# Filling and refilling the expert weight slots in finer pieces, and short matmuls in the routing's gaps

## The chip, the cores and the metric

One Trainium2 chip; the kernel runs on one of its cores. The metric is the device time of one execution in microseconds (us), median of three runs. TensorE (PE) multiplies, VectorE (DVE) and ScalarE (ACT) work elementwise, GpSimd (POOL) issues the gathers, and SyncE (SP) issues all other DMA transfers, in the order of its program: a wait in it holds back every transfer behind it.

## The reference, cut to what matters

One layer of an encoder over 512 prompt rows and 64 sample rows of width 1024, all float32. First `x = x + W_out[mixers](RMSNorm(x) @ W_in)`, then a mixture of 32 experts in which every row goes to two of the eight experts of one group, then a last RMSNorm:

```
lc = t @ rc_w + rc_b                      # group: argmax of 4
lf = t @ rf_w + rf_b                      # 2 best of the group's 8 experts
h  = silu(t @ w_gate[e]) * (t @ w_up[e]) * gates[e]
y  = y + h @ w_down[e]
```

Each expert has two 1024x512 matrices (gate and up, 2 MiB each) and one 512x1024 matrix (down, 2 MiB). Together the 32 experts' weights are 192 MiB, nearly all that the kernel reads.

## The kernel before, in words

The work goes in this order: norm and input projection, mixers, output projection (`output`, L1529, two halves of five turns, one per tile of up to 128 rows), router logits and choice, and then one turn per expert (`turn`, L1744 for TensorE, L1335 for VectorE).

An expert's turn takes the first 64 rows that chose it. TensorE transposes them (`transpose_x`, L1652), VectorE scales them into `xT` (`work`, L1218), TensorE multiplies by gate and up in eight k steps (`gate_up`, L1658, four profiled matmul instructions per step), ScalarE and VectorE make `silu(g)*u` (L846, L1296), TensorE transposes that (L1675) and multiplies by down in four c steps (`down`, L1681). Rows are added back into x by one-hot matmuls (L1693) two turns later. The rows of expert 0 are picked by a matmul (`pick_rows`, L1617); those of later experts come by an indirect DMA on GpSimd (L641), three ahead.

Weights lie in three slots (`w1` for gate and up, `wd` for down), expert n in slot n % 3. Slot memory is shared with earlier stages: `w_in`, `w_out` and the mixer output lie in it, so SP's program (L449) fills the slots as those are used up: expert 0 and the first half of expert 2's up at L554 to L556, expert 1's gate and down at L558 and L559 after the first half of the output projection, half of expert 2's down before the last turn ends, and after the last turn (`wo_ps` 2*NT, L578) expert 1's up and expert 2's gate, 4 MiB in four transfers, among the stores of the normalised rows (`store_hn2`). From expert 3 on a slot is refilled as TensorE frees it (L589): half of gate and up when four k steps are done (`half_ps`), the other half after eight (`gu_ps`), down when `down` is done (`dn_ps`). For expert 3 the first half goes in two quarters (L517), the first released by `quarter_ps` after k step 1.

Between the choice of experts and the first expert's product TensorE has little work: `count_early`, `pick_rows(0, EARLY, 1)`, `places_late`, `pick_rows(EARLY, NT, 2)` and `transpose_x` (L1636 to L1639, L1787), each after a step of VectorE or ScalarE. In turn 0 TensorE also makes the lists of rows (`rows_of_places` on `onehot_v`, L1756, inside `gate_up`) and of gates (`onehot_g`, L1765 to L1767, after `gate_up`), and VectorE works out the blocks past the first 64 rows (`blocks_past_first`, `columns_past_first`, L1233 and L1251); turn 1's rows are transposed after turn 0's `down` (L1784). `stay_warm` (L1407) is a matmul whose result nobody reads; it is called at the start only.

Of the kernel before, what the change touches and what calls it, by code (L numbers as in the profile page):

```python
# [28 lines left out]
P = 128  # L29
D = 1024  # L30
KD = D // P
SEQ, DEC = 512, 64
T = SEQ + DEC
NT = 5
# [9 lines left out]
F = 512  # L44
# [72 lines left out]
def build(nc, x_prompt, x_sample, state_conv, state_pool, norm1_g, w_in, conv_w, pool_w, pool_scale,  # L117
# [236 lines left out]
    xg_in = [sem(f"xg_in{s}") for s in range(NSLOT)]  # L354
    w1_first, quarter_ps = sem("w1_first"), sem("quarter_ps")
    w1_last, wd_last, home_last = sem("w1_last"), sem("wd_last"), sem("home_last")
# [90 lines left out]
    with nc.Block() as block:  # L447

        @block.sync  # L449
        def _(sp):  # L450
# [65 lines left out]

            def load_first_quarters(e, s):  # L517

                for i, freed in enumerate((quarter_ps, main["half_ps"])):
                    sp.wait_ge(freed, 1)  # L520
                    k = slice(i * KD // 4, (i + 1) * KD // 4)
                    for a in range(2):
                        sp.dma_start(w1[s][:, a:a + 1, k, :].rearrange("p a k f -> p a (k f)"),
                                     (gate_v, up_v)[a][:, bass.ds(e, 1), k.start * F:k.stop * F]
                                     ).then_inc((w1_first, w1_in[s][0])[i], 16)

# [50 lines left out]
            load_down_half(2, 2, 0)  # L577
            sp.wait_ge(wo_ps, 2 * NT)  # L578
            load_gate_up(1, 1, parts=(1,), halves=(0,))
            store_hn2(3)  # L580
            load_gate_up(1, 1, parts=(1,), halves=(1,))
            load_gate_up(2, 2, parts=(0,))
            store_hn2(4)
# [4 lines left out]

            for n in range(NSLOT, NE):  # L589
                s, done = n % NSLOT, n - NSLOT + 1  # L590
                if n == NSLOT:
                    load_first_quarters(n, s)
                else:
                    sp.wait_ge(main["half_ps"], done)
                    load_gate_up(n, s, halves=(0,))
# [288 lines left out]
        def _(dve):  # L884
# [450 lines left out]
            def turn(n):  # L1335

                p, second = n // 2 - 1, n % 2
                work_h(main, n)
                if p >= 0 and n < NE - 1:
                    add_pair(p, (2, 3)[second])  # L1340
                work_hT(main, n)
                if n == NE - 1:
                    add_pair(p, 3)
                    add_pair(p, 4)
                if p >= 0 and n < NE - 1:
                    add_pair(p, (0, 4)[second])
                if n == 0:
                    dve.wait_ge(idx_ps, 2)
                    nc.vector.tensor_reduce(gate_of[:, 0:NE], ps[:, 6, NE:3 * NE].rearrange("p (c e) -> p e c", c=2), AX.X,
                                            ALU.add)  # L1350
                    blocks_past_first()
                if n < NE - 1:
                    work(main, n + 1)
                if p >= 0 and not second:
                    add_pair(p, 1)
                if n == 0:
                    columns_past_first()
                    dve.wait_ge(rows_in, 16)
# [45 lines left out]
        def _(pe):  # L1404
            mm = nc.tensor.matmul

            def stay_warm(count, x):  # L1407


                for _ in range(count):  # L1410
                    mm(ps[:, 4, :], x[:, 0:P], x[:, 0:512], start=True, stop=True)

# [116 lines left out]
            def output(half, *tiles, between=nothing):  # L1529
# [6 lines left out]
                if turns[-1] >= 4:  # L1536
                    pe.wait_ge(x2_ready, turns[-1] - 3)
                for i, k in enumerate(MIX_ORDER):
                    if turns[0] == 0:
# [3 lines left out]
                    for turn, j in zip(turns, tiles):  # L1543
                        n, t = TOK[j], slice(j * P, j * P + TOK[j])
                        for part, (m, w) in enumerate(((mix_hi[j][:, k, :], wo_hi), (mix_hi[j][:, k, :], wo_lo),
                                                           (mixT_lo[:, k, t], wo_hi))):
                            last = mm(ps[0:n, turn % 4, :], m, w[:, half, k, :], start=(i + part == 0),  # L1547
                                      stop=(i == KD - 1 and part == 2))
                        if i == KD - 1:
                            last.then_inc(wo_ps, 1)  # L1550
                    between(i)

# [83 lines left out]
            count_early()  # L1636
            pick_rows(0, EARLY, 1)
            places_late()
            pick_rows(EARLY, NT, 2)  # L1639

            def rows_of_places(bank, at, width, columns):
# [16 lines left out]
            def gate_up(S, n, s, landed, need, xT=xT, between=nothing):  # L1658
                pe.wait_ge(S["xT_ready"], n + 1)
                for k in range(KD):  # L1660
# [3 lines left out]
                    for h in range(2):  # L1664
                        last = mm(ps[64 * h:64 * h + 64, 1, :], lhs, w1[s][:, :, k, h * (F // 2):(h + 1) * (F // 2)],  # L1665
                                  start=(k == 0), stop=(k == KD - 1))
                    if k == KD // 4 - 1 and S is main and n == 0:
                        last.then_inc(quarter_ps, 1)
                    if k == KD // 2 - 1:
# [10 lines left out]

            def down(S, n, s, landed, need, last_half=None):  # L1681
                pe.wait_ge(S["hexT_ready"], n + 1)
                pe.wait_ge(landed, need)
                for c in range(F // P):
# [3 lines left out]
                    for h in range(2):  # L1688
                        last = mm(ps[64 * h:64 * h + 64, 3, :], lhs, wd[s][:, c, h * 512:(h + 1) * 512],  # L1689
                                  start=(c == 0), stop=(c == F // P - 1))  # L1690
                last.then_inc(S["dn_ps"], 1)

# [51 lines left out]
            def turn(n):  # L1744
# [8 lines left out]
                def first_turn(k):  # L1753
                    if k == 1:
                        pe.wait_ge(rows_ready, 1)
                        rows_of_places(6, 0, NE, onehot_v)  # L1756

                if n == NSLOT:
                    pe.wait_ge(w1_first, 32)
                gate_up(main, n, s, w1_in[s], need,  # L1760
                        between=last_turn if n == NE - 1 else first_turn if n == 0 else nothing)
# [81 lines left out]
```

## Time and profile before

| | us |
|---|---|
| median of 3 runs (693.9 to 694.58) | 694.57 |
| span of the profiled execution, first to last instruction | 692.9 |
| TensorE busy in it | 661.8 (96%) |
| VectorE busy in it | 295.6 (43%) |
| bytes moved by DMA | 229.15 MB |

The profiled execution's own time is its span and about the 1.7 us by which the median is above it. TensorE's busy share is an average of stages with different limits, and a matmul counts as busy however slowly it is fed. The granted clock of TensorE is a share of full speed: 1.00 is its level of 2.4 GHz and 0.50 that of 1.2 GHz. In rows of instructions the first number is the start in us, the second the duration; `x8` is the number of instructions merged into the row.

### The profile page before, as it was taken

The numbers are of one execution on the slowest core, as the hardware profiler recorded it, in microseconds if no ns is written. First come the engines' busy times: TensorE is split into PE (matmuls) and PEld (weight loads), VectorE is DVE, ScalarE is ACT, GpSimd is POOL, SyncE is SP. The second block draws the span as 40 slices with busy tenths as digits, with TensorE's granted clock in tenths as the row PEclk, the third lists the DMA queues.
The fourth block names the chain that finished last, engine by engine and source line by source line (L and its number), as shares of the span: only waits on it lengthen the run. The fifth ranks groups of instructions, "written<-read, shape, count | busy, mean of one in ns | idle before, by whom it ended". The sixth has DMA issues, their size and how long they took to land.

```text
span 692.9 us, 8889 instructions
## 1 busy us (share of the span) xinstructions
PE 661.8 (96%) x3773; PEld 366.5 (53%) x3773; DVE 295.6 (43%) x571; ACT 122.5 (18%) x215; POOL 43.4 (6%) x44
## 2 busy tenths in 40 slices
PE   7999999999998999999999999999999989889995
PEld 4999999887863443443434434434344333334432
DVE  5636228631165633345424433354243433323345
ACT  6522243201561000000100010001000001000005
POOL 2000000000001110001000100010000100000001
PEclk9999999999998999999999999999999999999999
DMA  9950600078459999999999999999999999999963
GB/s 291 341 144 2 243 1 1 1 291 343 157 197 362 405 423 416 420 419 420 417 420 419 421 417 419 420 419 418 420 418 420 419 420 418 419 421 420 420 249 136
DMA packets 45740, 229.15 MB, mean 331 GB/s; under 512 B 8001, under 2 KB 15194, under 8 KB 21636
## 3 DMA queue, kind: packets, MB, share of 16 engines
q1 hardware_dynamic: 43219, 224.00, 80.5%
q0 software_dynamic: 2480, 4.58, 1.8%
q8 instruction: 30, 0.49, 0.3%
q14 instruction: 11, 0.08, 0.0%
HBM read 227.26 MB, written 4.85 MB: 335 GB/s over the span
## 4 chain that ended last, share of the span: by engine, by line
PE 63%; SPq 18%; DMA 13%; DVE 3%; ACT 1%; issue 1%; DVEq 0%
PE ps L1665 18%; PE ps L1475 13%; SPq L532 12%; DMA w<-in_moe_w_up 12%; PE ps L1689 9%; PE ps L1547 8%; PE ps L1704 6%; SPq L538 6%; DMA x_sb<-in_x_prompt 1%; PE ps L1678 1%; PE ps L1574 1%; DVE hexT L1302 1%; PE ps L1628 1%; PE ps L1439 1%; PE ps L1441 1%
## 5 line engine op out<-in xcount | busy, mean ns | idle before, releaser
L1665 PE MATMUL ps<-w,xT 128*64 128x512 f32 x1024 | 228.9, 596 | 11.8 <-DMA w<-in_moe_w_up 10.1
L1665 PEld LDWEIGHTS ps<-w,xT 128*64 128x64 f32 x1024 | 72.8, 137 | 159.9 <-issue 139.6
L894 DVE TENSOR_TENSOR x_sb<-ps,x_sb 128x512 f32<-128x512 f32 (+2 forms) x163 | 106.3, 691 | 51.1 <-PE ps L1547 41.8
L1689 PE MATMUL ps<-wd,hexT 128*64 128x512 f32 x512 | 116.9, 598 | 2.9 <-DVE hexT L1302 0.5
L894 DVE TENSOR_TENSOR hexp<-silu_g,ps 128x256 f32<-128x256 f32 x32 | 13.5, 421 | 190.9 <-ACT silu_g L846 190.9
L1689 PEld LDWEIGHTS ps<-wd,hexT 128*64 128x64 f32 x512 | 33.9, 136 | 65.5 <-issue 55.2
L641 POOL DMA_INDIRECT xg<-hn_rows,idx x31 | 35.9, 1159 | 463.2 <-PE ps L1655 358.1
L1704 PE MATMUL ps<-y_hi,home 64*128 64x512 f32 (+1 forms) x308 | 64.3, 411 | 0.0
L1704 PE MATMUL ps<-y_lo,home 64*128 64x512 f32 (+1 forms) x308 | 61.0, 389 | 0.0
L850 ACT ACTIVATE y_hi<-ps,gate_of 128x512 fp32r<-128x512 f32 x32 | 22.0, 687 | 218.2 <-PE ps L1689 206.9
L846 ACT ACTIVATE silu_g<-ps 128x256 f32<-128x256 f32 x32 | 12.3, 385 | 210.0 <-PE ps L1665 210.0
L1475 PE MATMUL ps<-hT_hi,wi_hi 128*128 128x288 f32 x224 | 48.6, 299 | 0.0
L1475 PE MATMUL ps<-hT_lo,wi_hi 128*128 128x288 f32 x224 | 48.0, 296 | 0.0
L900 DVE SCALAR_TENSOR_TENSOR y_lo<-ps,gate_of,y_hi 128x512 fp32r<-128x512 f32 x32 | 24.0, 751 | 52.4 <-ACT y_hi L850 52.4
L1704 PEld LDWEIGHTS ps<-y_hi,home 64*128 64x128 f32 (+1 forms) x308 | 27.5, 173 | 31.8 <-issue 25.9
L1475 PEld LDWEIGHTS ps<-hT_hi,wi_hi 128*128 128x128 f32 x224 | 36.2, 189 | 0.5
L1475 PEld LDWEIGHTS ps<-hT_lo,wi_hi 128*128 128x128 f32 x224 | 36.1, 189 | 0.0
L1547 PE MATMUL ps<-wo_hi,mixT_lo 128*128 128x512 f32 (+1 forms) x80 | 31.2, 390 | 0.0
L1704 PEld LDWEIGHTS ps<-y_lo,home 64*128 64x128 f32 (+1 forms) x308 | 27.7, 173 | 6.4
L1547 PE MATMUL ps<-wo_hi,mix_whole 128*128 128x512 f32 x64 | 25.5, 399 | 1.2 <-issue 1.2
L1547 PE MATMUL ps<-wo_lo,mix_whole 128*128 128x512 f32 x64 | 24.9, 390 | 0.0
L894 DVE TENSOR_TENSOR xT<-ps,g2p 128x512 f32<-128x512 f32 x32 | 21.7, 677 | 1.4 <-PE ps L1655 1.4
(236 smaller groups left out, 598.3 us busy)
## 6 DMA issues: line engine op xcount, KB each, us to landing
wd<-in_moe_w_down SPq DMA_DIRECT2D x64, 1024.0 KB, 23.6
w<-in_moe_w_gate SPq DMA_DIRECT2D x62, 1024.0 KB, 24.6
w<-in_moe_w_up SPq DMA_DIRECT2D x62, 1024.0 KB, 26.3
wo<-in_w_out SPq DMA_DIRECT2D x2, 2048.0 KB, 10.9
x_sb<-in_x_prompt SPq DMA_DIRECT2D x4, 512.0 KB, 9.0
hn_rows<-hn2p SPq DMA_DIRECT2D x4, 512.0 KB, 3.7
w<-in_moe_w_gate SPq DMA_DIRECT2D x4, 512.0 KB, 12.9
w<-in_moe_w_up SPq DMA_DIRECT2D x4, 512.0 KB, 13.6
```

The costliest lines, as they stand in the source:

```text
L532: sp.dma_start(w1[s][:, a:a + 1, k, :].rearrange("p a k f -> p a (k f)"), (gate_v, up_v)[a][:, bass.ds(e, 1), k.start * F:k.stop * F]).the ...
L538: sp.dma_start(wd[s][:, 2 * half:2 * half + 2, :].rearrange("p (o c) d -> p o (c d)", o=1), down_v[:, bass.ds(e, 1), half, :]).then_inc(se ...
L641: nc.gpsimd.indirect_dma_start(out=out, out_offset=None, in_=hn2_rows, in_offset=bass.IndirectOffsetOnAxis(ap=at, axis=0), bounds_check=2 ...
L846: nc.scalar.activation(silu_g[:], ps[:, 1, 0:F // 2], ACT.Silu).then_inc(S["silu_ready"], 1)
L850: nc.scalar.activation(y_hi[buf][:], ps[:, 3, :], ACT.Copy, scale=gate).then_inc(S["hi_ready"], 1)
L894: return nc.vector.tensor_tensor(out, a, b, op)
L900: return nc.vector.scalar_tensor_tensor(out, a, s, b, op0, op1)
L1475: last = mm(ps[:, pair(n) + bank, 0:b - a], w, h[:, k, a:b], start=(k + part == 0), stop=(k == KD - 1 and part == 2))
L1547: last = mm(ps[0:n, turn % 4, :], m, w[:, half, k, :], start=(i + part == 0), stop=(i == KD - 1 and part == 2))
L1665: last = mm(ps[64 * h:64 * h + 64, 1, :], lhs, w1[s][:, :, k, h * (F // 2):(h + 1) * (F // 2)], start=(k == 0), stop=(k == KD - 1))
L1689: last = mm(ps[64 * h:64 * h + 64, 3, :], lhs, wd[s][:, c, h * 512:(h + 1) * 512], start=(c == 0), stop=(c == F // P - 1))
L1704: last = mm(ps[0:n, banks[h], :], home[buf][r, t], y[buf][r, :], start=(i == 0 and not residual), stop=(i == len(steps) - 1))
```

## The change

On SP, three things. The 4 MiB of expert 1's up and expert 2's gate are loaded in eight transfers of two k rows each, and three quarters of them are released during the last turn of the output projection (that turn now takes its k in natural order and raises `wo_read` after its steps 1, 3 and 5). Expert 3 is loaded in pieces: k row 0, row 1, rows 2 and 3, 4 and 5, 6 and 7, each when that step of turn 0 is done, then down by halves, the first released after two of the four c steps of turn 0's `down`. Turns 1, 2 and 3 on TensorE wait on the semaphores of these pieces.

On TensorE, four calls of `stay_warm` of 256 columns stand after `pick_rows(0, EARLY, 1)`, after `places_late`, after `pick_rows(EARLY, NT, 2)` and after the first `transpose_x`. In turn 0 the transposes for turn 1 move from behind `down` into its middle, and the gates' `rows_of_places` from ahead of `transpose_act` to behind `down`. On VectorE, turn 0 makes the next expert's `xT` before `blocks_past_first`, and takes the gates after it.

```diff
+            def load_first_pieces(e, s):
+                sp.wait_ge(piece_ps, 1)
+                load_rows(e, s, (0, 1), slice(0, 1), w1_first)
+                sp.wait_ge(piece_ps, 2)
+                load_rows(e, s, (0, 1), slice(1, 2), w1_first)
+                sp.wait_ge(main["half_ps"], 1)
+                load_rows(e, s, (0, 1), slice(2, 4), w1_in[s][0])
+                sp.wait_ge(piece_ps, 3)
+                load_rows(e, s, (0, 1), slice(4, 6), w1_first)
+                sp.wait_ge(main["gu_ps"], 1)
+                load_rows(e, s, (0, 1), slice(6, 8), w1_in[s][1])
+                sp.wait_ge(down_half_ps, 1)
+                load_down_half(e, s, 0)
+                sp.wait_ge(main["dn_ps"], 1)
+                load_down_half(e, s, 1)
...
-            sp.wait_ge(wo_ps, 2 * NT)
-            load_gate_up(1, 1, parts=(1,), halves=(0,))
+            for i in range(4):
+                if i < 3:
+                    sp.wait_ge(wo_read, i + 1)
+                else:
+                    sp.wait_ge(wo_ps, 2 * NT)
+                k = slice(i * KD // 4, (i + 1) * KD // 4)
+                for s, a in ((1, 1), (2, 0)):
+                    load_rows(s, s, (a,), k, w1_in[s][i // 2] if i % 2 else w1_early[s])
             store_hn2(3)
-            load_gate_up(1, 1, parts=(1,), halves=(1,))
-            load_gate_up(2, 2, parts=(0,))
             store_hn2(4)
...
+                if n < NE - 1:
+                    work(main, n + 1)
                 if n == 0:
+                    blocks_past_first()
                     dve.wait_ge(idx_ps, 2)
                     nc.vector.tensor_reduce(gate_of[:, 0:NE], ps[:, 6, NE:3 * NE].rearrange("p (c e) -> p e c", c=2), AX.X,
                                             ALU.add)
-                    blocks_past_first()
-                if n < NE - 1:
-                    work(main, n + 1)
...
             pick_rows(0, EARLY, 1)
+            stay_warm(1, cst, 2 * P)
             places_late()
+            stay_warm(1, cst, 2 * P)
             pick_rows(EARLY, NT, 2)
+            stay_warm(1, cst, 2 * P)
...
-                    if k == KD // 4 - 1 and S is main and n == 0:
-                        last.then_inc(quarter_ps, 1)
+                    if k in (0, 1, 5) and S is main and n == 0:
+                        last.then_inc(piece_ps, 1)
...
+                    if c == 1 and S is main and n == 0:
+                        last.then_inc(down_half_ps, 1)
+                        between()
...
-                if n == 0:
-                    pe.wait_ge(gates_ready, 1)
-                    rows_of_places(6, NE, 2 * NE, onehot_g)
...
+                elif n == 0:
+                    down(main, n, s, wd_in[s], need, between=lambda: transpose_x(main, 1, xg_in[1], rows_landed(1)))
+                    pe.wait_ge(gates_ready, 1)
+                    rows_of_places(6, NE, 2 * NE, onehot_g)
                 else:
                     down(main, n, s, wd_in[s], need)
-                if n == 0:
-                    transpose_x(main, 1, xg_in[1], rows_landed(1))
 
             transpose_x(main, 0, rows_taken, 1)
+            stay_warm(1, cst, 2 * P)
```

## Rows read from the trace of the kernel before

**Rows 1.** The page: GB/s in 40 equal slices, and the gathers' queue (packets, MB, share).

```profile
GB/s 291 341 144 2 243 1 1 1 291 343 157 197 362 405 423 416 420 419 420 417 420 419 421 417 419 420 419 418 420 418 420 419 420 418 419 421 420 420 249 136
...
q0 software_dynamic: 2480, 4.58, 1.8%
```

**Rows 2.** Waits of TensorE from 195 us on: total us, times, longest.

```profile
PE ps L1665 <- DMA w<-in_moe_w_up: 10.1, 9, 2.0
```

**Rows 3.** The chain that ended last, in order of time, near the end.

```profile
651.95 3.65 PE ps L1665 x16
```

**Rows 4.** Windows: PE, PEld, DVE, ACT, POOL busy (count), PEclk, DMA share, GB/s.

```profile
190.00:200.00 10.00, 10.00 (x65) 7.85 (x65) 5.24 (x27) 4.80 (x7) 0.00 (x0) 1.00 0.43 158
...
209.00:215.00 6.00, 3.59 (x19) 1.21 (x19) 4.50 (x14) 1.87 (x2) 0.00 (x0) 1.00 1.00 420
215.00:218.00 3.00, 3.00 (x9) 0.59 (x5) 1.24 (x2) 0.00 (x0) 0.00 (x0) 0.51 1.01 422
...
218.00:226.00 8.00, 8.00 (x44) 4.24 (x44) 3.10 (x13) 0.38 (x1) 3.31 (x3) 0.97 0.85 285
```

**Rows 5.** Timeline of TensorE up to the first expert's product.

```profile
209.15 0.20 PE L1611 MATMUL ps<-Mb,tri_b 128*128 128x64 bf16 x1
...
210.37 1.08 PE L1628 MATMUL ps<-hn2p,pick 128*64 128x512 f32 x4 [0.87 <-DVE pick L894]
...
213.14 0.66 PE L1655 MATMUL ps<-cst,xg 128*128 128x128 f32 x4 [0.69 <-ACT xg L842]
...
214.65 3.32 PE L1665 MATMUL ps<-w,xT 128*64 128x512 f32 x8 [0.85 <-DVE xT L894]
```

**Rows 6.** Timeline of TensorE at the start: a matmul of `stay_warm`.

```profile
9.10 1.02 PE L1411 MATMUL ps<-gated 128*128 128x512 f32 x2
```

**Rows 7.** The chain that ended last, turn 0 to the start of turn 1.

```profile
217.97 1.57 PE ps L1647 x10
219.55 5.30 PE ps L1665 x24
224.85 1.35 PE ps L1647 x10
...
227.15 3.65 PE ps L1689 x16
...
232.25 7.09 PE ps L1665 x32
```

**Rows 8.** Timeline of VectorE and GpSimd in turn 0.

```profile
220.80 1.20 POOL L641 DMA_INDIRECT xg<-hn_rows,idx  x1 [104.52 <-DVE idx L897]
...
225.31 0.42 DVE L894 TENSOR_TENSOR hexp<-silu_g,ps 128x256 f32<-128x256 f32 x1 [2.77 <-ACT silu_g L846]
...
227.14 0.41 DVE L894 TENSOR_TENSOR t_j<-ps,cst 128x256 f32<-128x256 f32 x1
...
236.53 0.06 DVE L1266 MEMSET small<- 128x5 f32 x1
```

**Rows 9.** Timeline of SP's DMA issues from 201 us to turn 1.

```profile
201.46 0.43 SPq L565 DMA_DIRECT2D hn_rows<-hn2p  x1
...
218.01 0.33 SPq L523 DMA_DIRECT2D w<-in_moe_w_gate  x1
218.38 0.43 SPq L523 DMA_DIRECT2D w<-in_moe_w_up  x1
...
236.31 0.43 SPq L532 DMA_DIRECT2D w<-in_moe_w_up  x1
```

**Rows 10.** DMA issues by window: 217.5 to 219, 235.5 to 237, 220.5 to 222 us; last number us to landing.

```profile
w<-in_moe_w_gate SPq DMA_DIRECT2D x1, 512.0 KB, 4.2
w<-in_moe_w_up SPq DMA_DIRECT2D x1, 512.0 KB, 5.1
...
w<-in_moe_w_up SPq DMA_DIRECT2D x1, 1024.0 KB, 8.6
...
xg<-hn_rows,idx POOLq DMA_INDIRECT x1, 5.3
```

More of the change, by code:

```diff
@@ L354, in build @@
     xg_in = [sem(f"xg_in{s}") for s in range(NSLOT)]
-    w1_first, quarter_ps = sem("w1_first"), sem("quarter_ps")
+    w1_first, piece_ps, down_half_ps = sem("w1_first"), sem("piece_ps"), sem("down_half_ps")
+    wo_read, w1_early = sem("wo_read"), {1: sem("w1_early1"), 2: sem("w1_early2")}
     w1_last, wd_last, home_last = sem("w1_last"), sem("wd_last"), sem("home_last")
@@ L515, in load_last_quarters, with load_rows @@
                                      (gate_v, up_v)[a][:, bass.ds(e, 1), k.start * F:k.stop * F]).then_inc(landed, 16)
[L517 to L525, printed above, removed]
+            def load_rows(e, s, parts, k, landed):
+                for a in parts:
+                    sp.dma_start(w1[s][:, a:a + 1, k, :].rearrange("p a k f -> p a (k f)"),
+                                 (gate_v, up_v)[a][:, bass.ds(e, 1), k.start * F:k.stop * F]).then_inc(landed, 16)
+            def load_first_pieces(e, s):
[13 more added lines that the diff above has]
+                load_down_half(e, s, 1)
             def load_gate_up(e, s, parts=(0, 1), halves=(0, 1), landed=None):
@@ L587, in _ @@
             sp.dma_start(row_ids[:], consts[:, NKEPT:NCONST]).then_inc(rows_in, 16)
-            for n in range(NSLOT, NE):
+            load_first_pieces(NSLOT, 0)
+            for n in range(NSLOT + 1, NE):
                 s, done = n % NSLOT, n - NSLOT + 1
[L591 to L595, printed above, removed]
+                sp.wait_ge(main["half_ps"], done)
+                load_gate_up(n, s, halves=(0,))
                 sp.wait_ge(main["gu_ps"], done)
@@ L1405, in _, with stay_warm @@
             mm = nc.tensor.matmul
-            def stay_warm(count, x):
+            def stay_warm(count, x, columns=512):
                 for _ in range(count):
-                    mm(ps[:, 4, :], x[:, 0:P], x[:, 0:512], start=True, stop=True)
+                    mm(ps[:, 4, 0:columns], x[:, 0:P], x[:, 0:columns], start=True, stop=True)
             pe.wait_ge(zeroed, 1)
@@ L1537, in output @@
                     pe.wait_ge(x2_ready, turns[-1] - 3)
-                for i, k in enumerate(MIX_ORDER):
+                last_read = turns[-1] == 2 * NT - 1
+                for i, k in enumerate(range(KD) if last_read else MIX_ORDER):
                     if turns[0] == 0:
@@ L1550, in output @@
                             last.then_inc(wo_ps, 1)
+                    if last_read and i in (1, 3, 5):
+                        last.then_inc(wo_read, 1)
                     between(i)
@@ L1679, in transpose_act, with down @@
                 last.then_inc(S["hexT_ps"], 1)
-            def down(S, n, s, landed, need, last_half=None):
+            def down(S, n, s, landed, need, last_half=None, between=nothing):
                 pe.wait_ge(S["hexT_ready"], n + 1)
@@ L1756, in first_turn, with second_turns, turn_of_pieces @@
                         rows_of_places(6, 0, NE, onehot_v)
+                def second_turns(k):
+                    if k == KD // 2 - 1:
+                        pe.wait_ge(w1_early[s], 32)
+                def turn_of_pieces(k):
+                    if k == KD // 2 - 1:
+                        pe.wait_ge(w1_first, 96)
+                if n in (1, 2):
+                    pe.wait_ge(w1_early[s], 16)
                 if n == NSLOT:
-                    pe.wait_ge(w1_first, 32)
-                gate_up(main, n, s, w1_in[s], need,
-                        between=last_turn if n == NE - 1 else first_turn if n == 0 else nothing)
+                    pe.wait_ge(w1_first, 64)
+                special = {0: first_turn, 1: second_turns, 2: second_turns, NSLOT: turn_of_pieces, NE - 1: last_turn}
+                gate_up(main, n, s, w1_in[s], need, between=special.get(n, nothing))
                 if p >= 0 and n < NE - 1:
```

## The prediction, made before the changed kernel ran

> **What bounds the kernel now.** I read the page's line of transfer rates first: from the fifteenth slice to the thirty-eighth the rate stands at 416 to 423 GB/s and never dips [rows 1]. Then TensorE's waits: the only large one is 10.1 us, in nine pieces, for expert weights [rows 2]. Then the chain: the last of these waits ends at 651.95, when the second half of gate and up for expert 30 has landed, and 41 us of fixed work follow to the end of the span at 692.9 [rows 3]. The reader is to see that TensorE, 96% busy, is fed at the pace of one transfer queue. An expert's weights are 6.29 MB, 15.0 us at 419 GB/s, and the gather of its rows adds 0.35 (4.58 MB for 31 gathers [rows 1]).
>
> So the end is set by the moment from which the queue is full without a gap. That moment is found in the windows and SP's issues. From 209 to 218 us the queue is full, at 420 and 422 GB/s, with what was asked for after the output projection; from 218 to 226, while expert 3 is loaded as turn 0 frees its slot, it moves 285 GB/s [rows 4]. The first pair of transfers of expert 4 goes out at 235.94 and 236.31 (the issue ahead of the row's is 0.37 earlier, as in the pair at 218), and the second lands 8.6 us later, at 244.9 [rows 9, 10]. From there on the rate never falls. If that landing comes x earlier, all 27 experts behind it do, and so does the end, as long as the 10.1 us of waits are not used up. The profile's span is 692.9 and the runs' median 694.57, so 1.67 us lie outside the span; I take them as unchanged and subtract the gain from the median.
>
> **The change, part by part.** I follow TensorE from `places_late` to the second expert's product, and then the queue.
>
> *Four short matmuls.* The nearest price is a matmul of 512 columns at the start, two instructions in 1.02 us [rows 6]; 256 columns are half, 0.5 us. The first stands ahead of `places_late`, which before follows its predecessor without idle time [rows 5]: all 0.5 us are on the path, since VectorE's picking waits for it. The other three fall into idle times of 0.87, 0.69 and 0.85 us [rows 5], longer than 0.5, and cost nothing; were that cover gone they would cost 0.5 each. Bounds for the four together: 0, if the predecessor ends sooner than the choice, and 1.2 us if they run at half clock (1.0 for the first, 0.1 to 0.3 over each of the idle times for the others). I take 0.5: the clock is 1.00 from 209 to 215 us [rows 4]. The first product starts at 215.15 instead of 214.65.
>
> *The clock.* From 215 to 218 us the granted clock is 0.51, its level of 1.2 GHz; before it TensorE was busy 3.59 of 6 us at full clock [rows 4]. The first eight instructions of the product take from 214.65 to 217.97, 3.32 us; the other 24 take 5.30, so eight take 1.77 at full clock [rows 5, 7]. The ten list matmuls between them take 1.57, and ten like them 1.35 [rows 7]. If the clock stays up, 1.55 and 0.2 us go. With the short matmuls the same 6 us have some 1.5 more of work in them, 5.1 of 6. Whether that is enough no row shows, so the bounds are 0 and 1.75; I take 1.75, since the stretch then looks more like the one from 190 to 200, busy throughout at clock 1.00 [rows 4], than like itself. The product and its lists take 1.77 + 1.35 + 5.30 = 8.4 us in place of 10.2.
>
> *Turn 0 reordered.* Before, the product's end at 224.85 is followed by the gates' matmuls, and `down` starts at 227.15, 2.3 us later. The activation is ready at 225.73 [rows 8], but its transposes wait until 226.2 behind those matmuls: 0.4 us go. `down` takes 3.65, and the transposes (0.66 for their like [rows 5]) with the wait for `xT` another 1.45, to the second product at 232.25 [rows 7]. After, the transposes stand in the middle of `down`, `xT` is made beside its second half, and 1.35 us of gates' matmuls follow: 5.6 in place of 5.1, 0.5 lost. These cancel within 0.1. The gather for those transposes was issued at 220.80 and landed 5.3 us later [rows 8, 10]; its list comes about 1.2 us sooner, it would land at 225, and the transposes stand at about 227.5: no wait.
>
> *VectorE.* Its block arithmetic from 227.14 to 236.59 [rows 8] holds 1.45 us of waiting for and making `xT`; the other 8.0 us now start when `xT` is ready, about 228.8, and end at 236.8. Two steps for expert 0, its mask and its low part, follow before VectorE can take turn 1's activation, which is due when the second product ends: 2.7 us after the arithmetic before (239.34 against 236.59 [rows 7, 8]), 1.3 us after. Turn 1's list matmuls, priced like the others at 1.35, cover another 1.35. So I cost it at nothing; without that cover, turn 1's `down` is late next.
>
> So the second product starts 0.5 later for the short matmul and 1.75 earlier for the clock, with -0.1 to 0.1 for the order: **1.2 us earlier**, at 231.05, and the release of expert 4's first half moves from 235.94 to about 234.75.
>
> *The queue.* A pair of 512 KB transfers that finds the queue nearly empty lands 5.5 us after its first issue (218.01 to 218.38 + 5.1) [rows 9, 10]. It holds 1.05 MB, 2.5 us; a pair of 1 MB each would need 2.5 us more, 8.0. Before, expert 4's pair needed 9.0 (235.94 to 244.9): 1.0 us of it was work ahead, expert 3's down, released only after `down`, and a gather. After, expert 3 is asked for at (first product + 0.9, 1.8, 5.0, 6.7, 8.4 us) 216 to 224, its down halves at 227.5 and 230. The pair asked for at 220.1 lands at 225.6; 2.5 us per MB after that, and 1.1 for three gathers, bring the rest of gate and up to 231.7, down to 236.7, a fourth gather to 237.1, and expert 4's pair to 242.1. Its own issue plus 8.0 gives 242.75, which is later: the queue no longer delays it, and it lands 2.2 us earlier, 1.2 from TensorE and 1.0 from the backlog that is gone. The bounds are 1.2 (as much backlog as before) and 2.2; with only 0.6 us in hand in a sum of many transfers I take **1.9**.
>
> *Early quarters.* Before, the queue was full until 218 and had moved only 158 GB/s from 190 to 200 us [rows 4]; now 3 MiB of the 4 move in that hole, and it runs dry before the first piece. If the pieces had to wait until 218, expert 3, 6.9 MB with its gathers or 16.4 us, would land between 234.4 and 237.4 (without or with the 3.0 us that the pair above needs beside its bytes), against 237.1 in this sum. So I cost this part at nothing: what hides it is the slow release of turn 0. On SP's queue the store of tile 3, issued at 201.46 [rows 9], now has up to 4.2 MB ahead of it; with all of that still to move it would land 10 to 12 us later, by 213, when VectorE's place lists, which wait for it, get the picked rows that TensorE transposes at 213.14 [rows 5].
>
> Sum: 694.57 - 1.9 = 692.7.
>
> **A rule against it.** The second transfer of the 512 KB pair lands 5.1 us after an issue 0.37 later, 1.27 us after the first: its bytes at 413 GB/s and no fixed cost between them [rows 9, 10]. By the Trainium skill, "DMA: Bandwidth & Descriptors", section "Rules for kernel authors", transfers should be at least 1 MiB, and its fit in "Anatomy of one DMA" gives each a fixed 2 us. The change has eight more transfers, four of them for expert 3; with 2 us each in series its load would end 8 us later and the kernel be some 5 us slower. The row shows the fixed part overlapped, so the sum goes by the row.
>
> **Rivals.** *The clock falls all the same.* For it: nothing shows what keeps it up. Then the second product starts 0.5 us later than before; expert 4's pair, with the queue free, lands at 236.45 + 8.0 = 244.45, 0.5 earlier. Time 694.1, no measurable change. Chance 0.22. It is also the case in which that part of the change does not do what it says.
>
> *VectorE or the gather ends last in turns 0 and 1.* The cover is 1.3 and 1.35 us for two steps; 0.7 us missing would give back 0.7 of the 1.9: 693.4. Chance 0.13.
>
> *Small pieces move slowly, and the kernel is slower.* While expert 3 came in quarters the queue moved 285 GB/s [rows 4]. If that was the pieces' own speed and not their late release, its 4.2 MB of gate and up, now all in pieces, take 14.7 us and not 10: 4.7 us more, and expert 4's pair lands at 242.1 + 4.7 = 246.8, 1.9 later than before: 696.5. It decides from a delay of 2.8 us, below some 330 GB/s. Against it are the pair's landings above. The rule of the Trainium skill points this way. Chance 0.07.
>
> **Chances and range.** About 0.2%, 1.39 us, is what a measurement of this kernel can tell from no change. The forecast has 0.58; its terms run from 1.2 (TensorE's shift alone) to 2.7 (first short matmul free, all of the backlog gone), so most of it, 0.50, is faster by over 1.39. With a few hundredths from the VectorE rival that is 0.54 faster; the clock's rival, the rest of VectorE's and the forecast's low end give 0.39 the same; the slow pieces 0.07. The range goes from 694.57 - 2.9 = 691.7 to the clock's rival with 0.3 us of scatter, 694.7, and leaves out the slower one.
>
> **What would show it.** Right: clock 1.00 from 215 to 218 us; the first eight product instructions in about 1.8 us; the second product at about 231; expert 4's first pair issued near 234.8 and landed within 8 us; waits of TensorE for weights of about 9.5 us. Wrong: clock 0.5 there; a wait of TensorE for `hexT` or a gather in turns 0 and 1; expert 3's pieces landing further apart than their bytes at 419 GB/s; or an end that moves by something else than that landing, which would overturn the queue as the bound.

## The result, and the profile after

Measured beside each other, the changed kernel took 696.41 us (median of 12 executions, 693.36 to 697.17) and the kernel before 694.27 (12, 693.24 to 694.58): ratio 1.0022, 95% interval 1.0013 to 1.0031. The forecast was 692.7, faster, in a range of 691.7 to 694.7. It was wrong in sign and outside its range.

Yet the profiled execution of the changed kernel (693.36 us, span 691.5), the shortest of its twelve, looks nearly as forecast. First TensorE's wait for weights from 195 us on, the row that answers to [rows 2], then its chain through turns 0 and 1, which answers to [rows 7], and the last wait for weights, which answers to [rows 3] (columns: start, duration, line and number of instructions):

```profile
PE ps L1686 <- DMA w<-in_moe_w_up: 9.6, 10, 1.8
```

```profile
208.98 0.63 PE ps L1426 x2
...
214.93 1.94 PE ps L1686 x8
...
218.19 5.32 PE ps L1686 x24
...
225.45 1.94 PE ps L1710 x8
...
227.98 1.87 PE ps L1710 x8
...
231.19 7.02 PE ps L1686 x32
...
650.55 3.65 PE ps L1686 x16
```

The first row is the first short matmul. The first eight product instructions take 1.94 us instead of 3.32, `down` stands in two halves with the transposes between them, and the second product starts at 231.19; the forecast said 231.05. The windows show why, with the columns of [rows 4]:

```profile
209.00:215.00 6.00, 5.28 (x25) 2.24 (x27) 3.83 (x11) 1.87 (x2) 0.00 (x0) 1.00 0.75 304
215.00:218.00 3.00, 3.00 (x18) 1.59 (x18) 1.52 (x2) 0.00 (x0) 0.00 (x0) 1.00 0.30 68
```

The clock is 1.00 from 215 to 218 where it was 0.51, and the queue, full before, has run dry (68 GB/s). Last the issue and landing of expert 4's first pair, which answer to [rows 9, 10] (last number of the second fence: us from issue to landing):

```profile
234.81 0.33 SPq L545 DMA_DIRECT2D w<-in_moe_w_gate  x1
235.19 1.12 SPq L545 DMA_DIRECT2D w<-in_moe_w_up  x1
```

```profile
w<-in_moe_w_gate SPq DMA_DIRECT2D x1, 1024.0 KB, 6.4
w<-in_moe_w_up SPq DMA_DIRECT2D x1, 1024.0 KB, 8.5
```

Issued at 234.81 (forecast 234.75), the pair lands at 235.19 + 8.5 = 243.7 (forecast 242.75; before 244.9), and the span ends 1.4 us earlier than the one read for the forecast. So two things had to be explained: why the other executions do not show this gain, and what the longer ones are.

### The profile page after: what moved, and what is told of

Its sections match the earlier page's. It is cut to its first block, busy times and chain, and to the rows that moved or that the text cites. A ratio compares the mean times of both kernels' runs of the same rounds, so it can differ in the third digit from the quotient of the medians.

```text
span 691.5 us, 8916 instructions
## 1 busy us (share of the span) xinstructions
PE 662.9 (96%) x3781; PEld 367.4 (53%) x3781; DVE 295.8 (43%) x571; ACT 122.3 (18%) x215; POOL 42.1 (6%) x44
## 4 chain that ended last, share of the span: by engine, by line
PE 62%; SPq 24%; DMA 9%; DVE 3%; ACT 1%; issue 1%; DVEq 0%
PE ps L1686 17%; SPq L545 16%; PE ps L1490 13%; PE ps L1710 9%; PE ps L1563 8%; SPq L551 8%; DMA w<-in_moe_w_up 8%; PE ps L1728 6%; PE ps L1592 1%; PE ps L1699 1%; DVE hexT L1317 1%; PE ps L1646 1%; PE ps L1454 1%; PE ps L1456 1%; PE ps L1455 1%
```

## The experiments

### The whole change again, and three of its parts undone

Theory A was that the long executions of the changed kernel come from falls of the clock, theory B that they come from the transfers. In the same series of executions the kernel before took 695.91 us (31, 694.67 to 699.25).

The change as it is. 

> The changed kernel again, unaltered. Its twelve runs lie between 693.4 and 697.2 us, those of before between 693.2 and 694.6, and its profiled execution (693.4) went by the forecast. Theory A (clock): the long runs are executions in which the clock falls at other moments than in the profile; a long one shows the first product at clock 0.5 or a further stretch at 0.5, and TensorE later by 2 to 4 us at the second product. Theory B (transfers): a long run has the second product at about 231 us as before, but the weights land later, and TensorE's waits for weights are 12 us or more instead of 9.6. Both expect a spread of some 3 us again.

Measured: 694.75 us (10 executions), ratio 0.998 [0.9967, 0.9993]; first landing of expert 4 at 243.9. The sign is the other one than above, and both intervals exclude 1. The ten executions spread over 1.4 us, where both theories expected some 3: the long executions did not come in this series, so the three runs that follow can't tell A from B.

Without the four short matmuls (this line goes in four places):

```diff
-            stay_warm(1, cst, 2 * P)
```

> The four short matmuls left out, all else as changed. Theory A (the short matmuls shift work against the clock's falls and make the long runs): the spread falls back to that of before, about 1 us, and the median to 693 to 694.5. Theory B (the transfers make them): the spread of some 3 us stays and the median is near 696. The first product at half clock costs 1.5 us on TensorE, the first short matmul's 0.6 us come back.

Measured: 694.58 us, 0.9977 [0.9958, 0.9995]. The profiled execution's windows, and the product's first row of its chain:

```profile
209.00:215.00 6.00, 3.59 (x19) 1.21 (x19) 4.51 (x14) 1.87 (x2) 0.00 (x0) 1.00 0.78 317
215.00:218.00 3.00, 3.00 (x20) 1.62 (x18) 1.33 (x2) 0.00 (x0) 0.00 (x0) 1.00 0.32 88
```

```profile
214.74 1.94 PE ps L1683 x8
```

TensorE is busy for 3.59 of 6 us, exactly as in [rows 4], and yet the clock stays at 1.00. From 205 to 209 us the clock is 1.00 too, where the profile read for the forecast has 0.60. What TensorE did from 209 to 215 doesn't decide by itself whether the clock falls after it.

The quarters of the slots released only after the output projection's last turn:

```diff
+            sp.wait_ge(wo_ps, 2 * NT)
             for i in range(4):
-                if i < 3:
-                    sp.wait_ge(wo_read, i + 1)
-                else:
-                    sp.wait_ge(wo_ps, 2 * NT)
+                if i == 1:
+                    store_hn2(3)
...
-            store_hn2(3)
```

> The eight transfers of 512 KB for experts 1 and 2 all wait for the end of the last output turn, as before; the rest as changed. Theory B1 (the early quarters do it): median 693 to 694, spread about 1 us. Theory A or B2 (pieces of expert 3): the spread of 3 us stays. Forecast's own sum: no change in the short runs, since the release of turn 0 hides the early transfers.

Measured: 694.61 us, 0.9989 [0.9979, 0.9999]; no difference from the whole change.

Expert 3 loaded in large pieces as before:

```diff
-                load_rows(e, s, (0, 1), slice(0, 1), w1_first)
...
-                load_rows(e, s, (0, 1), slice(1, 2), w1_first)
+                load_rows(e, s, (0, 1), slice(0, 2), w1_first)
...
-                load_rows(e, s, (0, 1), slice(4, 6), w1_first)
...
-                load_rows(e, s, (0, 1), slice(6, 8), w1_in[s][1])
-                sp.wait_ge(down_half_ps, 1)
+                load_rows(e, s, (0, 1), slice(4, 8), w1_in[s][1])
+                sp.wait_ge(main["dn_ps"], 1)
                 load_down_half(e, s, 0)
-                sp.wait_ge(main["dn_ps"], 1)
```

> Expert 3 is refilled as before: k rows 0 and 1 together, 2 and 3, then 4 to 7, then down whole after its last matmul; early quarters, short matmuls and the new order stay. Theory B2 (small pieces of expert 3 upset the transfers): spread about 1 us, median 693 to 694.5. Theory A or B1: the spread of 3 us stays, median near 696.

Measured: 696.17 us, 1.0000 [0.9984, 1.0015]. Issue and landing of expert 4's first pair:

```profile
235.36 0.33 SPq L540 DMA_DIRECT2D w<-in_moe_w_gate  x1
235.74 1.54 SPq L540 DMA_DIRECT2D w<-in_moe_w_up  x1
```

```profile
w<-in_moe_w_gate SPq DMA_DIRECT2D x1, 1024.0 KB, 7.8
w<-in_moe_w_up SPq DMA_DIRECT2D x1, 1024.0 KB, 10.1
```

It lands at 245.8, 1.9 us after that of the whole change, but this profiled execution took 696.87 us, longer than the median of its own kernel; two profiles further down that load expert 3 in the same large pieces land the pair at 244.5 and 244.7. In this series the pieces are the one part whose absence shows in the median, by 1.4 us; the two intervals overlap, and the next series does not repeat it. The kernel is no slower without the other two.

### Is it the slowest of 16 engines, and the instruction loads?

The trace also records when each of the 16 DMA engines reports its share of a transfer. Between the first and the last of these reports of one pair lie 3.9 to 5.3 us at expert 4's first pair and 9.6 to 11.7 at expert 30's, in every run but the one below with more instructions. By the Trainium skill, "DMA: Bandwidth & Descriptors", section "Why a DMA increments its semaphore by 16 and not by 1", the engines finish independently and the data is there only when all have counted; the trace agrees. Theory C made of this: a pair waits for the slowest engine, and 16 KB loads of instructions (queue q8 of the profile page, 30 packets) set single engines back. Theory D: the change slows the stream itself. The kernel before took 694.76 us (29, 693.58 to 698.34) here.

> The changed kernel once more, unchanged, against the kernel before, with more executions. Theory C (a pair lands when the slowest of the 16 DMA engines is done, and each load of instructions, a 16 KB packet of about 1 us, sets one engine back): the first pair of expert 4 lands at 243.6 to 244.2 us as in the two profiles so far, the end stands 442.1 to 442.6 us and the growth of the engines' spread behind it, and the median is 1.0 to 1.5 us below that of the kernel before on the same chip, with single executions of both kernels lying 3 to 4 us apart. Theory D (the change itself makes the stream behind it slower): the median is equal to or above that of the kernel before, the first pair lands at 243.6 to 244.2 all the same, and the remainder is over 443.

Measured: 697.26 us (12, 694.74 to 698.46), 1.0022 [1.0005, 1.0038]. Twelve executions lie in two groups, 694.7 to 695.7 and 697.2 to 698.5; the profiled one is of the shorter. Its remainder, the span less the first landing and the growth of the spread, is 442.5 (693.6, 245.0 and 6.1), so the mark by which D differed, over 443, did not come. C missed the median, which was to be below that of the kernel before, and the first landing (243.6 to 244.2). Of the longer group there is no profile.

Pieces and new order alone (the two parts undone above left out together):

> The changed kernel without the four short matmuls and with the eight transfers of the slots' first filling released only after the last turn of the output projection: the pieces of expert 3 and the new order of turn 0 remain. Theory C: as the whole change, since the first two of its parts measured nothing in runs of their own: first pair of expert 4 at 243.8 to 244.6 us, median within 0.7 us of the whole change. Theory D, if the part that harms the stream is one of the two left out: 1 us or more below the whole change.

Measured: 696.02 us, 1.0014 [0.9995, 1.0033]; first landing 243.65. That is 1.2 us below the whole change, where C expected no more than 0.7 and D 1 or more; with executions 4 us apart it decides nothing. Six executions with a mean granted clock of 0.994 or more have a median of 694.67 us, six with 0.989 to 0.992 one of 696.7.

The new order of turn 0 alone, with expert 3 loaded and all transfers released as before (the first filling stays in eight transfers):

> Only the new order of turn 0 on TensorE and VectorE; the transfers of the kernel before, no short matmuls. Theory C: the second product starts at 231 to 232.5 us, as far as the clock allows, but expert 3's down waits for the whole of turn 0's down, so that the first pair of expert 4 lands at 245 to 246 us, 1 to 2 us later than in the whole change; median that of the kernel before to within 1 us. Theory D: the stream behind it as in the kernel before, remainder 442.2.

Measured: 695.40 us, 1.0007 [0.9992, 1.0023]; first landing 244.5 (C expected 245 to 246) with the second product at 231.63. It is 0.6 us ahead of pieces and order together, so the 1.4 us for the pieces above are not repeated.

The change, and idle work for GpSimd, for its instruction loads alone:

```diff
...
                 gather(xg[:, s, :], idx[:, n:n + 1], xg_in[s])
+                if n > NSLOT:
+                    if n > NSLOT + 1:
+                        pool.wait_ge(pad_step, n - NSLOT - 1)
+                    for i in range(224):
+                        last = nc.gpsimd.memset(pad[:, i:i + 1], 0)
+                    last.then_inc(pad_step, 1)
```

> The changed kernel, and on GpSimd 224 memsets of one byte per partition after each gather from expert 4 on, which nothing waits for: 6272 more instructions, 401 KB of program, about 24 more packets of 16 KB on the instruction queue beside the 30 of now. Theory C: each sets one of the 16 DMA engines back by about 1.1 us; on average 24 x 1.1 / 16 = 1.7 us per engine, and the slowest more than that, so the end stands 450 to 453 us behind the first landing of expert 4 (447.9 to 448.7 so far), and the time is 2 to 4 us above the changed kernel's on the same chip. Theory D (the scatter has nothing to do with instruction loads): the time is that of the changed kernel within 0.7 us.

Measured: 725.25 us (724.14 to 726.35), 1.0427 [1.0401, 1.0454]. Theory C's direction, ten times its size. From the page, the instruction queues; then the rates in 40 slices of the stretch from 245 to 682 us; then TensorE's wait for weights:

```profile
q8 instruction: 30, 0.49, 0.3%
q14 instruction: 60, 0.48, 0.2%
```

```profile
GB/s 319 419 423 418 416 420 417 418 418 419 417 422 416 420 417 418 419 416 417 422 414 407 421 411 406 364 418 366 423 334 410 358 421 369 416 372 421 377 408 293
```

```profile
PE ps L1695 <- DMA w<-in_moe_w_up: 27.7, 19, 3.6
```

The new instructions went to q14, which has 60 packets instead of 11. For the first half of the stretch the rate is still 419 GB/s, and yet the pairs land ever later. The 32 reports of the pair that landed at 485.6 us (16 engines, two transfers), each as us ahead of the last, worked out from the trace:

```
24.2 24.2 22.8 21.8 21.8 21.7 21.7 21.4 21.2 21.1 20.8 20.7 20.7 20.7 20.6 20.3
20.0 19.9 19.2 19.2 18.6 18.3 18.3 17.9 17.9 17.8 17.6 17.6 17.2 17.1  2.3  0.0
```

Thirty of them are in 17 us or more ahead of the last two. Two reports are one engine's share of the pair: it seems that one engine is late and all wait for it. The landing of expert 30 came 30.4 us later behind the first one than in the changed kernel (437.8 against 407.4), 0.62 for each of the 49 packets. That these packets did it, and not something else that the memsets do, is argued and not shown: the memsets write to all partitions, and one engine alone is late. I had spread the packets over 16 engines.

### More profiles of both kernels

The shortest answer was to profile the kernel before again. Theory E: longer executions have one more stretch at half clock ahead of the stream.

> The changed kernel, one more profile, to see what a long execution (697 to 698 us) is made of beside a short one (694 to 695.5). Theory C (instruction loads): the end stands 442.1 to 442.6 us and the growth of the engines' spread behind the first landing of expert 4; in a long execution the growth is 8 to 9 us where it was 5.8 to 6.4. Theory E (clock): the growth is 6 to 6.5 and the first landing is 245.5 to 247 instead of 243.7, because one more stretch of 3.4 us at 0.50 of the clock lies between 200 and 243 us, or the 41.0 us behind the last landing grow.

> The kernel before, one more profile. Theory C: remainder 442.1 to 442.6 and the growth of the spread; first landing of expert 4 at 244.9 to 245.5. Theory E: an execution above 695 us has its first landing after 246, with a stretch at 0.50 of the clock ahead of it, and growth of the spread as in a short one.

The third and fourth of this set repeat them:

> As the first look at the changed kernel: if this execution is 2 us or more longer or shorter than that one, theory C puts the difference into the growth of the engines' spread, theory E into the first landing or the 41.0 us behind the last.

> As the first look at the kernel before: the difference between the two executions is in the growth of the spread (theory C) or in the first landing or the tail (theory E).

Measured: changed 694.40 and 694.69 us, before 694.45 and 693.73, one execution each. No long one among them; but the kernel before, in its 694.45 us, has no fall at 215. Its windows and chain:

```profile
209.00:215.00 6.00, 4.05 (x21) 1.16 (x17) 4.23 (x16) 1.67 (x2) 0.00 (x0) 1.00 1.00 416
215.00:218.00 3.00, 2.54 (x14) 1.16 (x15) 2.05 (x3) 0.20 (x1) 0.00 (x0) 1.00 1.02 427
```

```profile
215.46 1.94 PE ps L1665 x8
...
231.41 7.09 PE ps L1665 x32
```

The row of 3.32 us that the forecast rests on [rows 5, 7] is 1.94 here, and the second product starts at 231.41, without any change. Four more profiles, in a series where the kernel before took 695.75 us (27, 693.8 to 698.4):

> The changed kernel, one more profile. Its executions lie at 693.4 to 695.7 us or at 696.3 to 698.5 us; all profiles so far are of the first kind. Theory C (instruction loads set single DMA engines back): an execution of the second kind has the same first landing of expert 4 (243.7 to 245.0) and a spread of the engines that grows by 8 us or more. Theory E (clock): its first landing is 1.5 to 3 us later, with one or two more stretches of 3.4 us at 0.50 between 200 and 243 us, and the spread grows by 5.4 to 6.5 us as in the others.

> Pieces and order alone, one more profile: its executions alternated between 694.0 to 694.8 us at a mean clock of 0.994 to 0.995 and 695.7 to 699.4 us at 0.989 to 0.992. Theory E: an execution at 0.992 or below has a stretch at 0.50 in turn 0, and a second product that starts at 232 us or later. Theory C: the second product at 231 to 231.5 in both kinds.

> The changed kernel, a fourth look, with the same expectations as the third: a longer execution has its time either in a later first landing of expert 4 (theory E) or in a spread that grows by 8 us or more (theory C).

> The order alone, one more profile: theory E puts an execution above 696 us down to a stretch at 0.50 in turn 0 or in the routing, theory C to a spread that grows by 8 us or more.

Measured: the change 694.45 us, 0.9982 [0.9967, 0.9997], and 694.67, 0.9989 [0.9978, 1.0]; pieces and order 693.97, 0.9978 [0.9962, 0.9995]; order alone 694.71, 0.9986 [0.9974, 0.9999]. Every variant is ahead here, where each was level or behind in the section above. The last wait's end, in order alone and in pieces and order:

```profile
650.92 3.65 PE ps L1676 x16
```

```profile
651.40 3.65 PE ps L1681 x16
```

Last the kernel before against itself, its text unchanged:

> The kernel before, a third look of its own; in the last series its executions were the longer ones (693.8 to 698.4 us at a mean clock of 0.987 to 0.997). Theory E: an execution above 696 us has its first landing of expert 4 after 246 us, with a stretch at 0.50 between 200 and 243 us, and a spread that grows by 5 to 6.5 us. Theory C: first landing at 244.0 to 245.0 and a spread that grows by 8 us or more.

> The kernel before, a fourth look, with the same expectations: a longer execution has its time either in a later first landing of expert 4 (theory E) or in a spread that grows by 8 us or more (theory C); an execution of 694 to 695 us with no stretch at 0.50 at 215 us lands expert 4's first pair at 244.0 to 244.3, one with such a stretch at 244.9 or later.

Measured: 694.30 us, 0.999 [0.9971, 1.001], and 694.94, 0.998 [0.9963, 0.9998], against 695.78 (15) for the same kernel. So a ratio of 0.998 whose interval excludes 1 comes out where nothing differs. The second of these two profiles has the fall again:

```profile
215.00:218.00 3.00, 3.00 (x9) 0.55 (x5) 1.15 (x2) 0.00 (x0) 0.00 (x0) 0.50 1.01 422
```

```profile
214.56 3.45 PE ps L1665 x8
...
232.16 7.09 PE ps L1665 x32
```

By the last expectation, a profile without the fall was to land expert 4's first pair at 244.0 to 244.3 and one with it at 244.9 or later. They came at 244.48 and 244.64; over all five profiles of the kernel before the means are 244.25 and 244.78, so that the fall is worth 0.5 us there.

All profiles of both kernels, and two of each of two variants, with starts and landings worked out from the traces as above (us; "growth" is that of the engines' spread between the two landings):

```
                  second    first pair   expert 30    growth   clock at
                  product   of expert 4  half 2 lands          215 to 218
before (read)     232.25      244.91       651.90      5.8      0.51
before            231.41      244.19       651.58      6.3      1.00
before            231.26      244.07       650.88      5.4      1.00
before            231.64      244.48       651.20      5.7      1.00
before            232.16      244.64       652.19      6.2      0.50
changed (first)   231.19      243.69       650.51      5.8      1.00
changed           231.34      243.90       651.44      6.4      1.00
changed           231.52      245.01       652.56      6.1      1.00
changed           231.39      244.20       651.55      5.9      1.00
changed           231.95      244.51       651.85      5.9      1.00
changed           231.44      243.76       651.30      6.3      1.00
changed           231.45      243.86       651.36      6.2      1.00
pieces and order  231.50      243.65       651.25      6.4      1.00
pieces and order  231.23      243.70       651.35      6.3      1.00
order alone       231.63      244.47       650.69      5.1      1.00
order alone       231.16      244.71       650.87      4.9      1.00
```

Five profiles of before land expert 30 at 651.55 on average, seven of the changed kernel at 651.51; behind it follow 41.0 us in each. That is no difference. Over the 19 profiles apart from the one with more instructions, the time between the two landings (406.2 to 408.2) goes with the growth of the spread (correlation 0.96): their difference, which is the time from the first report of one pair to the first report of the other, is 401.0 to 401.5 in all. From the mean of the one pair's 32 reports to the mean of the other's it is 405.4 to 405.6. So the stream as a whole runs alike in all of them; what differs is how far behind its slowest engine ends.

**What stays open.** Executions of 696 to 698.5 us fell on the changed kernel in two series and on the kernel before in others, and no profile caught one of either. The one long execution with a profile is that with large pieces (696.87 us). It has no stretch at half clock from 190 to 260 us, where theory E wanted one, and its spread grows by 6.7 us, not by the 8 or more of theory C; its first pair lands at 245.8, later than in any other profile, and why is open. In pieces and order alone they go with a lower mean clock, which is for theory E; elsewhere that tie is mostly weaker. Why the changed kernel had more of them when it was measured first can't be said. No variant was ahead of both kernels in every series either: pieces and order came out at 1.0014 and at 0.9978. That instruction loads make the growth in the plain kernels differ was not shown either, only that with more of them one engine fell behind.

## Why the prediction was wrong

*Short matmuls:* right. The first stands on the path with 0.6 us (forecast 0.5), the others hide. Its upper bound was added up wrong: 1.0 and what is over the idle times, 0.13, 0.31 and 0.15, is 1.6 and not 1.2.

*The clock:* this step failed, and with it most of the sum. It took 1.75 us from a fall at 215 us as if the kernel before always had it. Two of its five profiles have it, three don't, and those reach the second product at 231.26 to 231.64, as the changed kernel does (231.19 to 231.95). The means, 231.74 and 231.47, are 0.3 us apart, not 1.2. The fall costs 1.65 us: from the first product to the second it takes 17.60 us with it and 15.95 without.

In the three without it the stretch at half clock ahead of it began at 203.2 to 203.9 us and not at 204.6 to 204.8, and `places_late` started 0.7 to 1.0 us later (210.03 in the second profile, 209.22 in the one read): part of the cost stayed. By the Trainium skill, "TensorE: Matmul & The Clock Gate", section "Part 1: The HAM clock gate", the gate's check does not start with the kernel, so that one kernel meets it at other places from run to run; these five profiles agree. The cost that stayed stands at the last matmuls of the router's logits, here in the profile read and in the second one:

```profile
203.20 1.12 PE L1574 MATMUL ps<-rw,hn2T 128*64 128x36 f32 x16 [0.59 <-DVE hn2T L1187]
```

```profile
203.12 1.84 PE L1574 MATMUL ps<-rw,hn2T 128*64 128x36 f32 x16 [0.60 <-DVE hn2T L1187]
```

The matmuls of `pick_rows` behind them take as long at half clock (the profile read) as at full clock (the second profile of the changed kernel):

```profile
204.48 3.88 PE L1628 MATMUL ps<-x_sb,pick 128*64 128x512 f32 x8
```

```profile
204.40 3.87 PE L1646 MATMUL ps<-x_sb,pick 128*64 128x512 f32 x8
```

So the falls cost the five profiles of before 0.6 to 1.65 us on this path, 1.1 on average. In the seven of the changed kernel they cost at most 0.15: five have no stretch at half clock there, and two have one from 204.7 and 205.3 us, on `pick_rows`. Why five have none, where all five of before have one, no run shows. The clock gave back 1.1 us, then, and not 1.75, and the first short matmul and the new order took all but 0.3 of it. I had weighed whether the clock would fall after the change, but not whether it always fell before.

Whether the short matmuls keep the clock up stays open. Five profiles without them stay at 1.00 from 215 to 218 us, so they are not needed for it. But none of those five had a fall at 204.6 to 205.3 us; of the profiles that had one, the two of the kernel before, without short matmuls, fall again at 215, and three with them (two of the changed kernel, one with late quarters) don't.

*Turn 0 reordered:* from the product to the second product it takes 16.26 us, against 15.95 in the kernel before at full clock (215.46 to 231.41): 0.3 lost, where the step said none within 0.1. TensorE now waits 0.9 us for the activation, a wait that the gates' matmuls had filled.

*VectorE:* right, no wait of turn 1 for it. The rival of a late VectorE or gather did not come.

*The queue:* this step failed too, in the term for the backlog. The pair asked for at 220.1 was to land 5.5 us later, at 225.6, a price read from a pair that was issued ahead of any gather. It took 7.1 us and landed at 227.2; the second pair of the kernel before (221.46 to 227.86) had taken 6.4. What follows is late by as much or more: expert 3's last piece of up landed 9.5 us after its issue at 223.90, at 233.4 (forecast 231.7), its second half of down at 238.7 (236.7), so hardly before the 239.2 of the profile that I had read. The 2.1 MB of expert 4's pair are 5.0 us at 419 GB/s, and 238.7 + 5.0 is the 243.7 of its landing: it still stood behind expert 3's work. From its first issue it took 8.9 us, where the forecast had 8.0 and the profile read 9.0; on average over all profiles it is 9.0 in both kernels. Of the 0.7 to 1.0 us nothing came. Why that second pair took 7.1 us is not shown.

*The end moves with the first landing:* this held for the mean of the 16 engines and failed for the last of them. The mean of the changed kernel's reports is 0.3 us ahead at expert 4's pair (241.7 against 242.0) and still at expert 30's (647.2 against 647.5). But TensorE waits for the slowest engine, and that comes 3.4 to 5.8 us behind the mean at expert 30, in the kernel before alone 3.6 to 4.6, which hides 0.3 us. It can turn a small order round: order alone lands expert 4's first pair 0.9 us later than pieces and order (244.6 against 243.7) and expert 30's half 0.5 us earlier (650.8 against 651.3), with two profiles of each.

*Early quarters:* right, nothing; the queue ran dry as forecast.

Of the rivals, "the clock falls all the same" had the effect (none to be measured), but not the cause: at 215 us it fell neither here nor, mostly, before. "Small pieces move slowly" gave 696.5, near the measured 696.41, yet its mechanism is not there: in the first profile of the changed kernel the 256 KB pieces landed in 2.8 to 4.1 us, and expert 3's gate and up ended 1.7 us later than forecast and not 4.7. The medians point either way: with large pieces the kernel took 696.17 us where it took 694.75 with small ones, and in the next series 695.40 where it took 696.02. The fixed 2 us that the forecast quotes from the Trainium skill ("DMA: Bandwidth & Descriptors", "Anatomy of one DMA") are given there for transfers that GpSimd issues; these are issued by SyncE, and no run here shows a cost of theirs in series.

The last error is in the scale. The bound of 0.2% for what a measurement can tell stood beside three executions within 0.7 us. The kernel before ranges over 693.2 to 699.3 in all series, and against itself it came out at 0.998; a ratio of 1.0022 in two series and 0.998 in two others (the last three on three chips) says of this change only that its effect is below what these series resolve.

## What to carry to other kernels

Before costing a stretch at half clock from one profile, take a second profile of the same kernel: here the fall that was read was there in two executions out of five, in the others a cheaper one stood elsewhere, and all together were worth 1.1 us and not 1.75. A stream of weights ends with its slowest DMA engine, so a head start that is smaller than the scatter of that engine is not yet a gain at the end. And before a difference of 0.2% is believed, measure the unchanged kernel against itself.

## What the runs showed of the hardware that was not expected

Small instructions on an engine that nobody waits for cost 28 us here (725.25 against 697.26): with 49 more loads of 8 KB, one of 16 DMA engines, as it seems, fell 17 to 24 us behind the others while the total rate stayed at 419 GB/s for half the stream. The rate line cannot show it; only landings that get later at a full rate do. And the reports of the 16 engines of one plain pair drift from some 4 to 10 us apart over 400 us of a full queue, while the mean of them keeps its pace to within 0.2 us. Eight matmuls of `pick_rows` took 3.88 us with the clock at 0.50 for most of them and 3.87 at 1.00, while the product's first eight took 3.32 and 1.94: a stretch at half clock can cost nothing.
